# An encoder kernel on eight cores: loads reordered, the attention's division on VectorE, the last two tiles one by one, and the final norm's factor by a power on GpSimd

**Trace summary.** One profiled execution on the slowest core, in us unless ns is written; L12 is line 12 of the kernel. 1 busy time (PEld: TensorE's weight loads), 2 busy tenths in 40 slices (PEclk: granted clock), 3 DMA queues, 4 the chain that ended last, 5 costly groups with the idle time before them and its releaser, 6 DMA issues.

```text
span 864.4 us, 14647 instructions; the slowest of 8 cores (852.5 to 864.4 us)
## 1 busy us (share of the span) xinstructions
PE 742.1 (86%) x5132; PEld 417.8 (48%) x5197; DVE 448.0 (52%) x683; ACT 366.8 (42%) x522; POOL 337.0 (39%) x310
## 2 busy tenths in 40 slices
PE   1699999999999999999999994387978988888743
PEld 0243455555655455574444472154655656565332
DVE  1444344555549999923234430135575765765542
ACT  1388843333434334322222231045564665656621
POOL 2034244444254557652233231262454263352232
PEclk9799999999999999999999998598999999999776
DMA  9943554110039400352354189901024315324232
GB/s 187 241 109 72 74 74 71 28 26 1 2 37 166 76 13 13 98 98 80 140 195 134 61 164 182 250 2 25 14 49 113 111 25 135 95 42 122 73 78 82
DMA packets 46231, 76.89 MB, mean 89 GB/s; under 512 B 18896, under 2 KB 33872, under 8 KB 42576
## 3 DMA queue, kind: packets, MB, share of 16 engines
q1 hardware_dynamic: 39680, 53.09, 21.2%
q0 software_dynamic: 6480, 22.87, 17.6%
HBM read 77.85 MB, written 16.78 MB: 109 GB/s over the span
## 4 chain that ended last, share of the span: by engine, by line
PE 65%; DMA 11%; ACT 7%; DVE 7%; issue 5%; POOL 3%; SPq 1%; DVEq 0%; POOLq 0%; ACTq 0%
PE ps L1257 29%; PE ps L1327 7%; PE ps L1324 7%; DMA TK<-rot 5%; PE ps L1232 4%; PE ps L1376 4%; PE ps L1368 4%; PE ps L1386 4%; DMA TB<-rot 3%; DMA XC<-xt 3%; PE ps L1419 2%; DVE HT L927 2%; PE ps L1338 1%; ACT PR L829 1%; POOL SGR L613 1%
## 5 line engine op out<-in xcount | busy, mean ns | idle before, releaser
L1257 PE MATMUL ps<-HT,UGA 128*128 128x512 bf16 (+1 forms) x624 | 129.2, 357 | 0.8
L829 ACT ACTIVATE PR<-ps 128x2048 bf16<-128x2048 f32 x48 | 89.9, 1873 | 29.8 <-PE ps L1405 29.8
L541 POOL TENSOR_TENSOR YB<-YB,SGF 128x512 bf16<-128x512 bf16 (+1 forms) x40 | 70.7, 1789 | 44.7 <-DVE YB L1036 29.7
L1257 PEld LDWEIGHTS ps<-HT,UGA 128*128 128x128 bf16 x640 | 61.0, 98 | 54.4
L520 POOL TENSOR_TENSOR M<-M,UC 128x512 f32<-128x512 f32 (+1 forms) x40 | 54.1, 1353 | 81.8 <-DVE M L993 79.1
L1232 PE MATMUL ps<-WV,HT 128*128 128x512 bf16 x282 | 70.9, 402 | 8.1 <-DVE HT L927 7.2
L1368 PE MATMUL ps<-HT,WQ 128*128 128x256 bf16 x512 | 68.1, 293 | 10.5 <-DVE RA L1079 5.3
L1327 PE MATMUL ps<-YB,WO 128*128 128x512 bf16 (+1 forms) x315 | 68.3, 357 | 0.3
L1324 PE MATMUL ps<-YA,WO 128*128 128x512 bf16 (+1 forms) x314 | 68.1, 357 | 0.3
L1386 PE MATMUL ps<-YT,WO 128*128 128x256 bf16 x512 | 62.0, 279 | 6.0 <-DMA YT<-Y 6.0
L613 POOL TENSOR_TENSOR SGR<-SG,RD 128x512 f32<-128x512 bf16 x32 | 33.3, 1042 | 82.9 <-DVE RD L1099 82.7
(11 more groups left out here) (115 smaller groups left out, 1165.1 us busy)
## 6 DMA issues: line engine op xcount, KB each, us to landing
XC<-xt SPq DMA_DIRECT2D x8, 1024.0 KB, 12.9
XO<-xt SPq DMA_DIRECT2D x4, 2048.0 KB, 9.1
XR<-x_kept SPq DMA_DIRECT2D x8, 1024.0 KB, 7.1
out<-XR SPq DMA_DIRECT2D x8, 1024.0 KB, 4.3
x_kept<-XO SPq DMA_DIRECT2D x3, 2048.0 KB, 9.3
UGA<-w_uga POOLq DMA_DIRECT2D x8, 512.0 KB, 6.9
WO<-w_o POOLq DMA_DIRECT2D x8, 512.0 KB, 22.3
WV<-w_v POOLq DMA_DIRECT2D x8, 256.0 KB, 14.5
```

The source lines that it names most:

```text
L541: pool.e.tensor_tensor(out=y, in0=y, in1=SGF[n % 3][:, 0:w], op=ALU.mult).then_inc(yb_done, 1)
L829: act.e.activation(out=PR[i % 2][:, j, :, :].rearrange("p h q -> p (h q)"), in_=PS[:, 0:4, :].rearrange("p b n -> p (b n)"), func=AF.Exp, ...
L1257: m = pe.e.matmul(p[:, 0:size], w(kc), HT[:, kc, n0:n0 + size], start=kc == 0, stop=kc == 7)
```

**Starting point.**

| | before |
|---|---|
| time, median of 3 runs (range) | 863.73 us (860.3 to 864.54) |
| the profiled execution: its time, and its span on the slowest core | 866.02 us, 864.4 us |
| spans of the 8 cores | 852.5 to 864.4 us |
| TensorE busy with matmuls | 742.1 us (86%) |
| VectorE, ScalarE, GpSimd busy | 448.0, 366.8, 337.0 us |
| DMA, mean over the span | 89 GB/s (76.89 MB) |
| granted TensorE clock, mean of the core | 0.944 |

**Task.**

```python
def rms_norm(x, g):
    xf = x.astype(jnp.float32)
    y = xf * lax.rsqrt(jnp.mean(xf * xf, axis=-1, keepdims=True) + EPS)
    return (y * g.astype(jnp.float32)).astype(x.dtype)
...
    for layer in range(DEPTH):
        if layer % 2 == 0:
            h = rms_norm(x, norm_0)
            z = h @ w_in_0  # (B, S, MIX0_IN)
            ...
            ya = spatial_gating_mixer(a_u, a_v, a_spatial_w_0, a_spatial_b_0, a_v_norm_0) * jax.nn.silu(a_gate)
            yb = multiscale_pool_mixer(b_x, b_group_w_0, b_scale_0) * jax.nn.silu(b_gate)
            x = x + jnp.concatenate([ya, yb], axis=-1) @ w_out_0
        else:
            h = rms_norm(x, norm_1)
            z = h @ w_in_1  # (B, S, MIX1_IN)
            ...
            q = partial_rope(q.reshape(bn, s, N_HEADS, HEAD_DIM), pos)
            k = partial_rope(k.reshape(bn, s, N_KV_HEADS, HEAD_DIM), pos)
            v = v.reshape(bn, s, N_KV_HEADS, HEAD_DIM)
            y = windowed_gqa(q, k, v, sink_1) * jax.nn.silu(gate)
            x = x + y @ w_out_1
    return rms_norm(x, final_norm)
```

**Patch.**

- Start: the second chunk of `x` is asked for after the second piece of the `v` weights has landed, and the two halves of these weights after pieces of the first and of the second chunk.
- ScalarE computes one logarithm at the very start, whose result is not used.
- Between the layers: `TK` has a buffer for each chunk, and all five are asked for at once; the queries' weights are asked for during the last chunk of the output projection, and the gate's weights after the last piece of `TK`.
- Attention: `TB` for pair `P + 2` is asked for in pair `P`. VectorE multiplies the attention's result with the reciprocal of its denominator (`ON`), and GpSimd multiplies that with the gate; before, GpSimd multiplied the gate with the reciprocal and VectorE the attention's result with that. `fn` comes after the scores.
- Final norm: VectorE adds epsilon to the mean square, and GpSimd raises 256 columns to the power -0.5 in one instruction; ScalarE has no logarithm and exponential there any more.
- End: tiles 15 and 16 are projected, squared, normalised and stored one by one (`ot`, `ft`), with the sum of squares over the features on TensorE alone.

```diff
-        if not odd and P > 1:
-            r2('fn', P - 2)
         G.add([0, 1, 2, 3], 'sc', i, 0)
         if odd and prev:
             r2('oo', P - 1, 0)
         elif not odd and nxt:
             r2('nq', P + 1, 0)
+        if not odd and P > 1:
+            r2('fn', P - 2)
         if i > 1:
             G.add([6, 7], 'av', i - 1, 1)
         if odd and prev:
...
+
+    r2('ot', 15, 0)
+    r2('ot', 15, 1)
     G.add([6, 7], 'av', 16, 0)
+    G.add([0, 1], 'av', 16, 1)
     r2('fn', 6)
-    G.add([0, 1], 'av', 16, 1)
-    for k in range(4):
-        r2('oo', 7, k)
-    r2('fn', 7)
+    G.add([2], 'ft', 15)
+    r2('ot', 16, 0)
+    r2('ot', 16, 1)
+    G.add([3], 'ft', 16)
     return G
 
...
     Y1 = [at(f"Y1{i}", [128, D], BF16, L + 57664 + 2048 * i) for i in range(2)]
-    SGR = [at(f"SGR{i}", [128, 512], F32, L + 61760 + 2048 * i) for i in range(2)]
...
     XR = [at(f"XR{i}", [128, 8, 256], F32, Z + 8192 * i) for i in range(2)]
     RA = [at("RA0", [128, 512], F32, Z + 16384), at("RA1", [128, 512], F32, P1 + 32768)]
     YT = [at(f"YT{i}", [128, 8, 256], BF16, Z + 29824 + 4096 * i) for i in range(2)]
     TB = [at(f"TB{i}", [128, 2, 256], F32, Z + 38016 + 2048 * i) for i in range(2)]
...
-             'nq': nq_done, 'gt': sg_done, 'oo': x2_done, 'fn': f_ln, 'sc': exp_done, 'av': y_done}
+             'nq': nq_done, 'gt': sg_done, 'oo': x2_done, 'fn': f_ln, 'sc': exp_done, 'av': on_done,
+             'ot': xt_done, 'ft': t_ln}
...
         sp.e.dma_start(out=COLS[:], in_=d_cols[:, :, :]).then_inc(c_cols, 16)
+
+        sp.wait_ge(w_v[1], 16)
         for i in range(2):
             x_chunk(1, i, 4 * i, 4 * i + 4)
...
         def rot_chunk(c):
             n0, w = CH[c]
-            sp.e.dma_start(out=TK[c % 2][:, :, 0:w], in_=d_rot[:, :, n0:n0 + w]).then_inc(tk_in[c % 2], 16)
+            sp.e.dma_start(out=TK[c][:, :, :], in_=d_rot[:, :, n0:n0 + w]).then_inc(tk_in[c], 16)
...
+        def store_tile(i, half):
+            a = (i - 1) % 2
+            sp.wait_ge(oft_done, 8 * a + 4 * half + 4)
+            sp.e.dma_start(out=out[7, :, 4 * half:4 * half + 4, a * 128:(a + 1) * 128],
+                           in_=XR[1][:, 4 * half:4 * half + 4, a * 128:(a + 1) * 128]).then_inc(out_done[1], 16)
...
-        rot_chunk(1)
+        for c in range(5):
+            rot_chunk(c)
         rot_pair(0)
         rot_pair(1)
-        for c in (2, 3, 4):
-            sp.wait_ge(rot_done, c - 1)
-            rot_chunk(c)
-            if c == 3:
-
-                sp.wait_ge(h1_done, 40)
-                sp.wait_ge(x1_kept[4], 16)
-                x1_pair(0)
-                x1_pair(1)
+
+        sp.wait_ge(h1_done, 40)
+        sp.wait_ge(x1_kept[4], 16)
+        x1_pair(0)
+        x1_pair(1)
         for i in range(2, 17):
             P, odd = (i - 1) // 2, (i - 1) % 2
-            if not odd and P + 1 < 8:
-                sp.wait_ge(rot_done, rot_n(P - 1, 1))
-                rot_pair(P + 1)
             y_across(i - 1)
+            if odd and P + 2 < 8:
+                sp.wait_ge(rot_done, rot_n(P, 1))
+                rot_pair(P + 2)
             if not odd and P > 1:
                 store(P - 2)
                 sp.wait_ge(out_done[P % 2], 16 * (P // 2))
                 x1_pair(P)
         y_across(16)
         store(6)
-        store(7)
+        for i in (15, 16):
+            for half in range(2):
+                store_tile(i, half)
         sp.wait_ge(out_done[0], 64)
...
+        pool.wait_ge(x_in[0][1], 16)
         for i in range(4):
             pool.e.dma_start(out=WV[:, 0, 2 * i:2 * i + 2, :], in_=d_wv[:, 0, 2 * i:2 * i + 2, :]).then_inc(w_v[i], 16)
+
+        pool.wait_ge(x_in[1][0], 16)
         for i in range(4):
             pool.e.dma_start(out=WV[:, 1, 2 * i:2 * i + 2, :], in_=d_wv[:, 1, 2 * i:2 * i + 2, :]).then_inc(
                 w_v[4 + i], 16)
...
+                if c == 4 and f in (3, 5):
+
+                    i = (f - 3) // 2
+                    pool.wait_ge(pe_grp, N['o', 4, 2 * i + 1])
+                    pool.e.dma_start(out=WQ[:, i, :, :, :], in_=d_wq[:, i, :, :, :]).then_inc(w_q[i], 16)
...
         pool.e.memset(VV[:, :, :, 64:65], 2.0).then_inc(vv_ones, 1)
-        for i in range(2):
-            pool.e.dma_start(out=WQ[:, i, :, :, :], in_=d_wq[:, i, :, :, :]).then_inc(w_q[i], 16)
+
+        pool.wait_ge(tk_in[4], 16)
         for i in range(2):
             pool.e.dma_start(out=WGT[:, i, :, :], in_=d_wgt[:, i, :, :]).then_inc(w_gt[i], 16)
...
             pool.e.tensor_tensor(out=QR[P % 2][:, 2 * h:2 * h + 2, :].rearrange("p h n -> p (h n)"),
                                  in0=RA[(n - 1) % 2][:], in1=RW[(n - 1) % 2][:], op=ALU.add).then_inc(rot_done, 1)
 
-        def sgr(i, h):
+        def y_part(i, h):
             n = 2 * (i - 1) + h + 1
-            pool.wait_ge(rd_done, n)
+            pool.wait_ge(on_done, n)
             pool.wait_ge(sg_done, n)
-            if i > 1:
-                pool.wait_ge(y_done, n - 2)
-            pool.e.tensor_tensor(out=SGR[h][:].rearrange("p (h d) -> p h d", h=8),
-                                 in0=SG[i % 3][:, h * 512:(h + 1) * 512].rearrange("p (h d) -> p h d", h=8),
-                                 in1=RD[h][:, :, :].broadcast_to([128, 8, 64]), op=ALU.mult).then_inc(sgr_done, 1)
+            if i > 2:
+                pool.wait_ge(yt_in[i % 2 ^ 1], 16 * ((i - 1) // 2))
+            pool.e.tensor_tensor(out=Y1[i % 2][:, h * 512:(h + 1) * 512], in0=ON[h][:],
+                                 in1=SG[i % 3][:, h * 512:(h + 1) * 512], op=ALU.mult).then_inc(y_done, 1)
 
         def squares_01(P):
             pool.wait_ge(sq2_done, 4 * P + 2)
...
+
+        def power(r, n, done):
+            pool.wait_ge(mhalf_set, 1)
+            pool.e.tensor_tensor(out=r, in0=r, in1=MHALF[:, 0:1].broadcast_to([128, n]), op=ALU.pow).then_inc(done, 1)
+
+        def power_2(P):
+            pool.wait_ge(f_ln, P + 1)
+            power(RS[P % 2][:, 0:256], 256, rs2_done)
+
+        def power_tile(i):
+            a = (i - 1) % 2
+            pool.wait_ge(t_ln, a + 1)
+            power(RS[1][:, a * 256:a * 256 + 128], 128, rst_done)
...
             if odd:
-                sgr(i - 1, 0)
+                y_part(i - 1, 0)
+                y_part(i - 1, 1)
                 if P > 0:
                     squares_01(P - 1)
-                sgr(i - 1, 1)
+                    squares_of(P - 1, 2)
+                if P == 7:
+                    y_part(16, 0)
+                    y_part(16, 1)
                 if P > 0:
-                    squares_of(P - 1, 2)
                     squares_of(P - 1, 3)
                     squares_end(P - 1)
             else:
                 if P + 1 < 8:
                     q_sin(P + 1, 0)
                 if i > 1:
-                    sgr(i - 1, 0)
+                    y_part(i - 1, 0)
                 if P + 1 < 8:
                     q_add(P + 1, 0)
                     q_sin(P + 1, 1)
+                if i > 1:
+                    y_part(i - 1, 1)
+                if P + 1 < 8:
                     q_add(P + 1, 1)
-                if i > 1:
-                    sgr(i - 1, 1)
-        sgr(16, 0)
-        sgr(16, 1)
-        squares_01(7)
-        squares_of(7, 2)
-        squares_of(7, 3)
-        squares_end(7)
+                if P > 1:
+                    power_2(P - 2)
+        power_2(6)
+        power_tile(15)
+        power_tile(16)
...
                 act.e.activation(out=JUNK[:], in_=VB[:, t, :], func=AF.Square, scale=1.0 / 32,
                                  accum_out=ST[:, t:t + 1]).then_inc(v_sum, 1)
 
+
+        act.wait_ge(eps_set, 1)
+        act.e.activation(out=RD[0][:, 0, :], in_=EPSC[:], func=AF.Ln).then_inc(ln_first, 1)
         squares(0)
         norm_x(0)
...
             act.e.activation(out=SQF[k % 2][:].rearrange("p (h n) -> p h n", h=2),
                              in_=XR[P % 2][:, 2 * k:2 * k + 2, :], func=AF.Square).then_inc(sq2_done, 1)
 
-        def norm_2(P):
-            act.wait_ge(pe_grp, N['fn', P])
-            act.wait_ge(h1_done, 40)
...
-            square(7, k)
-        norm_2(7)
+        def square_tile(i, half):
+            a = (i - 1) % 2
+            act.wait_ge(xt_done, 2 * a + half + 1)
+            act.e.activation(out=SQT[a][:, 4 * half:4 * half + 4, :],
+                             in_=XR[1][:, 4 * half:4 * half + 4, a * 128:(a + 1) * 128],
+                             func=AF.Square).then_inc(sqt_done, 1)
+
+        square_tile(15, 0)
+        square_tile(15, 1)
+        square_tile(16, 0)
+        square_tile(16, 1)
 
     def dve_program(dve):
         def squares(c):
...
+
             n = 2 * (i - 1) + h + 1
             dve.wait_ge(pe_grp, N['av', i, h])
             dve.wait_ge(esk_done, 1)
@@ -1094,19 +1135,13 @@
                                 in1=ESK[:, 8 * h:8 * h + 8].rearrange("p (g h) -> p g h", g=2),
                                 op=ALU.add).then_inc(den_done, 1)
             dve.wait_ge(den_done, n)
-            if i > 1:
```

(189 more changed lines are left out.)

**Predicted.** In three of four touched stretches the kernel was taken to wait for transfers or a long serial chain, not arithmetic. 864 - 28 - 14 - 5 - 6 = 811 us; predicted 812 us, range 794 to 842.

**After the run.** The edit cost 29.8% of the run time.

| | before | after |
|---|---|---|
| time, median (range) | 864.13 us (860.3 to 864.76, 4 runs) | 1121.35 us (1120.94 to 1123.36, 4 runs) |
| ratio after / before, 95% interval | | 1.298 (1.294 to 1.302) |
| span of the profiled execution | 864.4 us | 1119.7 us |
| TensorE, VectorE busy | 742.1, 448.0 us | 747.4, 450.8 us |
| ScalarE busy | 366.8 us | 343.8 us |

The kernel became 30% slower. TensorE and VectorE are busy about as long as before, GpSimd twice as long. Parts 1 and 2 of the page after: the busy time of each engine, and its busy tenths in 40 equal slices of the span.

The account below looks back on a forecast made before the run.

Parts of the forecast that it names:

- the cost of a column of the power: Final norm on GpSimd: far less than 0.3 us a column expected, with a few microseconds at the end.
- The rival: Power on GpSimd: near 0.3 us a column, 256 columns take some 80 us, kernel near 1300 us; chance of slower 0.11.
- The end: After the last projection: one tile instead of two, squares summed on TensorE, shortens the closing chain; gain 6 us.
- start of the kernel: First input, landing after 22.71 us, comes sooner asked for alone, but later pieces share the same bytes; gain 5 us.
- layer change: Between the layers: most of 44.5 us waiting for the key table goes, about 16 us of bytes remain; gain 28 us.
- attention: Over seven pairs: table fetched a pair earlier, norm's matmul later and no longer waiting for the rotation; gain 14 us.
- The division: In the attention: it only changes places, and costs nothing.

**Why the prediction was wrong.**

The prediction said 812 us (its terms add up to 811; range 794 to 842) and faster; the kernel takes 1121.35 us and is 30% slower. The main cause of the outcome is the power on GpSimd: 256 columns take 42.1 us, and with that step alone put back to ScalarE's logarithm and exponential the same kernel takes 797.79 us, 323.6 us less. In the kernel before, the power alone makes 863.27 us into 1196.73 us (one run). Three windows of four pairs each, for what follows (the kernel before, the changed kernel, and the changed kernel with logarithm and exponential back; columns: busy time of TensorE, its weight loads, VectorE, ScalarE and GpSimd, with the number of instructions; granted clock, share of the DMA engines, GB/s):

```profile
646.09:782.39 136.30, 117.89 (x1212) 78.27 (x1221) 87.00 (x153) 80.87 (x81) 57.54 (x48) 0.95 0.34 87
...
610.01:891.33 281.32, 119.92 (x1214) 80.67 (x1221) 86.41 (x157) 67.69 (x65) 230.51 (x53) 0.71 0.15 42
...
603.22:718.40 115.18, 111.97 (x1224) 75.75 (x1220) 80.27 (x152) 80.22 (x81) 61.36 (x49) 1.00 0.39 102
```

- **The step that failed: the cost of a column of the power.** The prediction named the price that would turn the result ("near 0.3 us a column ... near 1300 us"), and set it aside with "I expect far less a column, with a few microseconds at the end". No row supported that. To expect far less a column, one had to take the 567 ns of the one row there was, the power of one column, for fixed cost almost whole. In the changed kernel 128 columns take 20.7 us and 256 take 42.1 us: counted from one column that is 159 and 163 ns a column, and only about 0.4 us are fixed. The rival came true at about half the price that the prediction gave it. The trace of the kernel before had a warning. GpSimd's adds there take 0.72 us for 256 columns and 1.27 us for 512, about 2.1 ns a column, and the add of epsilon on one column, just before each power, takes 0.22 us. The power took 0.35 us more than that add for its one column, and nothing showed how much of that would be paid 256 times.

```profile
L626 POOL TENSOR_TENSOR ACC<-ACC,SQF 128x512 f32<-128x512 f32 x14 | 17.8, 1273 | 19.4 <-ACT SQF L848 19.4
...
L631 POOL TENSOR_TENSOR ACCB<-ACC 128x256 bf16<-128x256 f32 x7 | 5.1, 723 | 1.1 <-POOL ACC L626 0.2
...
L503 POOL TENSOR_SCALAR ST<-ST x18: 220/222/2692, 50.0 to 111.3; 128x1 f32<-128x1 f32 x18
```

- **What GpSimd could hide.** In the kernel before, a pair lasted 34.1 us (four pairs from 646.09 to 782.39 us), and GpSimd was busy for 57.54 / 4 = 14.4 us of it: about 20 us were free. So anything above about 0.08 us a column (20 us over 256 columns) no longer fitted, a quarter of the 0.3 us at which the prediction saw the danger. A power of 42.1 us does not fit, and even the free time hid none of it: with the power alone in the kernel before a pair took 76.3 us, 42.2 us more. A pair of the changed kernel lasts 70.3 us (610.01 to 891.33 us, four pairs), 41.5 us more than the 28.8 us with logarithm and exponential back: 42.1 us of power, and then 28 us in which VectorE scales, gates and adds and TensorE works, because VectorE, ScalarE and GpSimd each run their list in order and the work of the next tile stands behind the wait for the factor. With VectorE's scaling moved one tile later a pair took 61.9 us and the kernel 1077.45 us: GpSimd is then busy for 57.4 us a pair, and that is most of what is left.
- **The end.** The prediction gave "a few microseconds" to the power there, and 6 us of gain to the last tiles one by one. Three powers of 42.1, 20.7 and 20.7 us stand one behind the other there. From the last matmul of the last tile's scores to the end of the span it took 41.2 us before, 109.4 us after, and 33.7 us with logarithm and exponential back.
- **The other terms.** They are read from the kernel with logarithm and exponential back, between the same landmarks (starts of matmuls on TensorE, and the span's end); a gain is that of the stretch that ends at the landmark. All four together gained 68.3 us, where the forecast had 53:

| us | before | after | after, with logarithm and exponential | gain of the stretch, forecast | measured in the last |
|---|---|---|---|---|---|
| first matmul of the gated mixers (start of the kernel) | 108.1 | 105.0 | 105.5 | 5 | 2.6 |
| first scores (layer change) | 571.1 | 540.6 | 540.8 | 28 | 27.7 |
| last matmul of the scores (attention) | 823.2 | 1010.3 | 762.4 | 14 | 30.5 |
| end of span (end) | 864.4 | 1119.7 | 796.1 | 6 | 7.5 |

  The end was sized well. At the start of the changed kernel the first input lands sooner, but the chain then waits for weights (8.09 us) and for the second chunk (11.04 us), so little is left.

  The layer change came out as forecast, but partly by luck. The forecast took the 44.5 us that the chain waited for the key table, less 16 us for the bytes of the gates' and the queries' weights. TensorE had the values to project during part of the 44.5 us and waited 26.5 us, in one piece, for the rotation of the keys:

```profile
L1257 PE MATMUL ps<-HT,WK 128*128 128x512 bf16 (+1 forms) x78 | 17.9, 392 | 26.6 <-DVE RA L1069 26.5
```

  With logarithm and exponential back 1.4 us of that wait are left, and no engine waits there for the queries' or the gates' weights. What still stands on the chain of the changed kernel is the key table itself (12.39 us) and the issuing of its pieces (8.86 us).

  The attention gained twice the forecast. The forecast let the landing of each pair's table drop out and the norm's matmul wait no more, and took less than the sum of the landings because TensorE is busy most of that stage; before, these landings stood on the chain six times, 27.4 us in all, and the gain was 30.5 us. A pair fell from 34.1 to 28.8 us (four from 603.22 to 718.40 us): TensorE's idle time fell from 4.6 to 0.8 us a pair, and its busy time, for which the forecast had no term, from 29.5 to 28.0 us, with the granted clock at 1.00 in place of 0.95. Over four pairs before, 10.9 of 18.4 us of that idle time ended with the rotation of the queries, which waits for the pair's table, and the queries' matmuls (L1368) took 304 ns each:

```profile
L1368 PE MATMUL ps<-HT,WQ 128*128 128x256 bf16 x256 | 36.5, 304 | 7.0 <-DVE XR L1130 3.7 <-DVE RA L1079 3.3
...
L1393 PE MATMUL ps<-ACCB,ONES 128*128 128x256 bf16 x4 | 1.1, 269 | 7.6 <-DVE RA L1079 7.6
```

  With the table ahead and logarithm and exponential back they took 273 ns, 30.6 us in place of 36.5, as much as the whole fall in busy time. How much each part of the change (the table ahead, the norm's matmul later, the products on VectorE) gives was not separated by a run.
- **The division.** It "costs nothing" was not tested by itself; no loss shows in the 797.79 us.

Of elementwise work the Trainium skill says (GPSIMD Engine Reference, section "Elementwise — side-by-side cycle accounting") that an add of two tensors takes GpSimd about 2.6 cycles per element, measured as 4497 ns for 2048 columns; by estimate that is 2.2 ns a column. The adds of the kernel before, at about 2.1 ns a column, agree; the power costs some 75 times as much a column here.

**What to carry to other kernels.**

Before an operation of one column is made into one of 256, measure it at two widths: one time at one width can't tell what is fixed from what is paid for each column. Then set its length against the free time of its engine in one period; what is longer becomes the period, and every engine that waits for it in its own order adds its work behind it. When a change has several parts and the sum is a loss, undo the suspected one first: here one part hid a gain of 7.5%. And price a wait on the chain by what the busiest engine loses to it: 44.5 us on the chain for the key table were 26.5 us of TensorE's waiting.

**What the runs showed of the hardware.**

- GpSimd's power costs 159 to 163 ns a column over 128 partitions, nearly in proportion to the columns (0.567, 20.7 and 42.1 us for 1, 128 and 256; 41.1 us for 256 with the power alone in the kernel before). The work that it replaced on ScalarE takes 0.48 us (logarithm), 0.42 us (exponential) and table loads of 1.28 us each.
- The long waits also came with a lower clock of TensorE. Over four pairs its mean granted clock was 0.71 in the changed kernel, which idled for up to 39.8 us at a time, and 1.00 with logarithm and exponential back. The two levels are 2.4 GHz (1.00) and 1.2 GHz (0.50), and one pair shows both: 0.50 while TensorE idles, 0.54 in the first 4.50 us of matmuls after that, then 1.00 (columns as in the windows further up):

```profile
640.00:650.00 10.00, 0.00 (x0) 0.00 (x0) 0.00 (x0) 0.00 (x0) 10.00 (x1) 0.50 0.00 0
...
656.50:661.00 4.50, 4.48 (x41) 3.44 (x42) 2.08 (x4) 0.00 (x0) 1.15 (x1) 0.54 0.59 238
661.00:670.00 9.00, 9.00 (x110) 7.04 (x107) 6.07 (x10) 5.41 (x6) 5.18 (x4) 1.00 0.66 177
```

  The sixteen matmuls right behind the wait took 3.57 us, the next sixteen of the same kind 1.75 us. But over the four pairs TensorE was busy for 119.9 us, against 112.0 us with logarithm and exponential back, so of the roughly 41 us that a pair lost, the lower clock accounts for 2.0 us at most. That an idle TensorE falls to 1.2 GHz is also what the Trainium skill says (TensorE: Matmul & The Clock Gate, Part 1); the trace agrees.
